# Reordering the loads and the first tiles at the start of a hybrid decoder layer on eight cores

### Which function is being tuned?

```python
h = rmsnorm(x, norm_pre)                         # x: (4, 4096, 2048)
proj = einsum('bsd,de->bse', h, w_in)            # 7168 columns
xa, ga, u, vb, gb, q, gc = split_cols(proj, [1024] * 7)
k_m, v_m = split_cols(rmsnorm(mem, mem_norm) @ w_kv, (1024, 1024))
ya = pool_mixer(xa, pool_w, pool_scale) * silu(ga)
# spatial_gating: vn = layernorm(vb) over 1024 columns, then a causal 128x128 mix per head
yb = spatial_gating(u, vb, sgu_ln_g, sgu_ln_b, sgu_w, sgu_b) * silu(gb)
yc = memory_cross_attention(q, k_m, v_m) * silu(gc)
y = concat([rmsnorm(ya, g_a), rmsnorm(yb, g_b), rmsnorm(yc, g_c)])
out = x + rmsnorm(y @ w_out, norm_post)
```

### What does the change do?

The next stage's first weight page, issued at tile 7 of the loop without a wait of its own, now waits until tile 11 of x has landed. The first part of the v weights waits for tile 0 and the second for tile 1, where all four pages waited for tile 1; the parts behind them have no wait, but stand behind those two in the same queue. Tile 4 is asked for after the third weight part instead of the first, tile 5 after the last instead of the sixth; tiles 6 and 7 follow tile 5. TensorE's order changes: both halves of tiles 0 and 1 are transposed ahead of the first v matmul, and tile 3 takes its first three parts after the others. The layernorm statistics of tiles 0 and 1 are taken with `bn_stats` and `bn_aggr` on VectorE instead of two passes on ScalarE, and their output is written in two halves.

```diff
-    ST_SL = 368
+    ST_SL, ST_BN = 368, ST_SO
@@ load_w
-                         sem=("d_pg%d", "d_ph%d")[i] % p, waits=waits)
+                         sem=("d_pg%d", "d_ph%d")[i] % p, waits=waits[i:i + 1])
...
-        dma_pool(page_bf(p), wp_d[W_INDEX[key]], writes=[b], sem="d_pg%d" % p)
+        dma_pool(page_bf(p), wp_d[W_INDEX[key]], writes=[b], sem="d_pg%d" % p, waits=waits)
...
-    pump(4, waits=[xt_b[1].wtok])
+    pump(1, waits=[xt_b[0].wtok, xt_b[1].wtok])
+    pump(3)
...
+    def v_bn(tt, hf):
+        b = v_bank(tt, hf)
+        stb = Buf("st_bn")
+        ln_half_b[tt, hf] = stb
+        c = ST_BN + 12 * tt + 6 * hf
+        P.op("dve", lambda e: e.bn_stats(out=stat[:, c:c + 6], in_=psb(b)), reads=[bank[b]], writes=[stb])
+
+    def v_bn_end(tt):
+        b = v_bank(tt, 0)
+        s0, s1 = ln_half_b[tt, 0], ln_half_b[tt, 1]
+        c = ST_BN + 12 * tt
+        mv = ST_LH0 + 2 * tt
+        P.op("dve", lambda e: e.bn_aggr(out=stat[:, mv:mv + 2],
+                                        in_=stat[:, c:c + 12].rearrange("p (a s) -> p a s", a=2)),
+             reads=[s0, s1], writes=[s1])
+        rstd_of(sc(mv + 1), sc(mv + 1), s1)
+        for hf in range(2):
+            P.op("dve", lambda e, hf=hf: e.tensor_scalar(out=vn_v(tt)[:, hf * 512:(hf + 1) * 512], in0=psb(b + hf),
+                                                         scalar1=sc(mv), scalar2=sc(mv + 1), op0=ALU.subtract,
+                                                         op1=ALU.mult),
+                 reads=[bank[b + hf], s1], writes=[vn_b[tt]])
+
-    W1, W3, W4 = wbuf(("v", 0, 0)), wbuf(("v", 1, 0)), wbuf(("v", 1, 1))
+    W2, W4 = wbuf(("v", 0, 1)), wbuf(("v", 1, 1))
     x_a(0)
     x_a(1)
+    for hf in range(2):
+        x_pe(0, halves=(hf,))
+        x_pe(1, halves=(hf,))
     x_a(2)
-    x_pe(0, halves=(0,))
-    x_pe(1, halves=(0,))
     x_a(3)
-    x_pe(2, halves=(0,))
-    x_load(4, [W1[0].wtok])
-    x_load(5, [W3[1].wtok])
-    x_load(6, [W4[1].wtok])
+    x_load(4, [W2[0].wtok])
+    x_load(5, [W4[1].wtok])
+    x_load(6)
     x_load(7)
-    x_pe(0, halves=(1,))
-    v_mm(0, 0, 0, 0)
-    v_mm(1, 0, 0, 0)
-    x_pe(3, halves=(0,))
-    v_mm(2, 0, 0, 0)
-    x_pe(1, halves=(1,))
-    v_mm(3, 0, 0, 0)
-    x_pe(2, halves=(1,))
-    v_mm(0, 0, 0, 1)
-    v_mm(1, 0, 0, 1)
-    x_pe(3, halves=(1,))
-    v_mm(2, 0, 0, 1)
-    v_mm(3, 0, 0, 1)
     for part in range(2):
-        for tt in range(4):
-            v_mm(tt, 0, 1, part)
+        v_mm(0, 0, 0, part)
+        v_mm(1, 0, 0, part)
+    x_pe(2)
+    for part in range(2):
+        v_mm(2, 0, 0, part)
+    x_pe(3)
+    for tt in range(3):
+        v_mm(tt, 0, 1, 0)
+    for kh, part in ((0, 0), (0, 1), (1, 0)):
+        v_mm(3, 0, kh, part)
     x_a(4)
-    for tt in range(2):
-        v_ln_half(tt, 0)
+    for tt in range(4):
+        v_mm(tt, 0, 1, 1)
+        if tt < 2:
+            v_bn(tt, 0)
+        else:
+            v_ln_half(tt, 0)
...
-    for tt in range(2, 4):
-        v_ln_half(tt, 0)
...
-    for tt in range(3):
-        v_mm(3, 1, tt // 2, tt % 2)
+    for kh, part in ((0, 0), (0, 1), (1, 0)):
+        v_mm(3, 1, kh, part)
+    for tt in range(2):
+        v_mm(tt, 1, 1, 1)
+        v_bn(tt, 1)
+        v_bn_end(tt)
+    x_a(5)
+    for tt in range(2, 4):
         v_mm(tt, 1, 1, 1)
         v_ln_half(tt, 1)
         v_ln_end(tt)
-        if tt == 1:
-            x_a(5)
-    v_mm(3, 1, 1, 1)
-    v_ln_half(3, 1)
-    v_ln_end(3)
@@ loop over tiles 4 to 15
         if tt == 7:
             sgu_mask()
-            pump(2)
+            pump(1, waits=[xt_b[3].wtok])
+            pump(1)
```

### What did one profiled run look like?

One profiled execution on the slowest core, in us unless ns is written; L12 is line 12 of the kernel. 1 busy time (PEld: TensorE's weight loads), 2 busy tenths in 40 slices (PEclk: granted clock), 3 DMA queues, 4 the chain that ended last, 5 costly groups with the idle time before them and its releaser, 6 DMA issues.

```text
span 1244.6 us, 17796 instructions; the slowest of 8 cores (1241.8 to 1244.6 us)
## 1 busy us (share of the span) xinstructions
PE 1210.0 (97%) x6126; PEld 583.5 (47%) x6248; DVE 488.6 (39%) x784; ACT 476.0 (38%) x895; POOL 216.6 (17%) x206
## 2 busy tenths in 40 slices
PE   6989999999999999999999999999999999999997
PEld 3445444444444455555554444444444444444443
DVE  4367533422323333444443233333332544343434
ACT  4477633322221323222225555555632232222222
POOL 1000001121121011211121111111222222222222
PEclk9999999999999999999999999999999999999998
DMA  9965513653325462645535441452795583544342
GB/s 226 232 190 141 93 62 70 114 97 66 64 59 85 77 103 43 107 83 95 92 66 101 81 85 33 78 90 68 162 211 134 164 276 95 157 148 109 96 108 68
DMA packets 50938, 137.83 MB, mean 111 GB/s; under 512 B 22785, under 2 KB 35201, under 8 KB 37137
## 3 DMA queue, kind: packets, MB, share of 16 engines
q0 software_dynamic: 7632, 50.86, 25.8%
q1 hardware_dynamic: 43218, 85.83, 23.5%
HBM read 153.39 MB, written 29.36 MB: 147 GB/s over the span
## 4 chain that ended last, share of the span: by engine, by line
PE 92%; DMA 4%; issue 1%; DVE 1%; ACT 1%; POOL 0%; DVEq 0%; SPq 0%; ACTq 0%; POOLq 0%
PE ps L280 91%; DMA mem_pages<-w_pages 2%; DMA mem_pages<-x 2%; PE ps L283 1%; ACT mem_pages L1034 0%; ACT mem_pages L392 0%; DVE mem_pages L396 0%; POOL mem_pages L295 0%; ACT L1034 0%; DVE stat L1029 0%; DVE mem_pages L1039 0%; DVE mem_pages L1160 0%; DVE mem_pages L752 0%; ACT stat L257 0%; SPq L292 0%
## 5 line engine op out<-in xcount | busy, mean ns | idle before, releaser
L280 PE MATMUL ps<-mem_pages 128*128 128x512 bf16 (+1 forms) x5662 | 1184.5, 368 | 11.1 <-ACT mem_pages L410 1.9
L280 PEld LDWEIGHTS ps<-mem_pages 128*128 128x128 bf16 x5784 | 557.3, 98 | 622.5 <-issue 14.7
L717 POOL TENSOR_TENSOR mem_pages<-mem_pages 128x512 f32<-128x512 f32 x72 | 91.3, 1268 | 599.7 <-ACT mem_pages L710 597.2
L704 ACT ACTIVATE mem_pages<-mem_pages,small_c 128x512 bf16<-128x512 f32 x96 | 68.8, 716 | 275.7 <-DVE mem_pages L776 148.4
L1134 DVE SCALAR_TENSOR_TENSOR mem_pages<-ps,stat,mem_pages 128x512 f32<-128x512 f32 (+1 forms) x130 | 96.5, 742 | 160.5 <-PE ps L280 131.5
L1142 POOL TENSOR_TENSOR mem_pages<-mem_pages 128x512 f32<-128x512 f32 (+1 forms) x65 | 81.5, 1253 | 249.7 <-ACT jk L1138 249.7
L1138 ACT ACTIVATE jk<-mem_pages 128x512 bf16<-128x512 f32 (+1 forms) x65 | 40.5, 623 | 214.8 <-DVE mem_pages L1134 214.8
L907 DVE TENSOR_TENSOR mem_pages<-mem_pages 128x526 f32<-128x526 f32 (+3 forms) x80 | 56.1, 702 | 100.8 <-ACT mem_pages L901 95.8
L766 DVE TENSOR_TENSOR mem_pages<-ps,mem_pages 128x512 f32<-128x512 f32 x32 | 22.1, 691 | 141.2 <-PE ps L280 141.2
L752 DVE CAST mem_pages<-ps 128x512 bf16<-128x512 f32 (+1 forms) x24 | 14.4, 602 | 124.6 <-PE ps L280 121.4
L736 ACT ACTIVATE mem_pages<-ps 128x512 f32<-128x512 f32 x96 | 54.5, 591 | 22.5 <-PE ps L280 19.1
(11 more groups left out here) (66 smaller groups left out, 438.5 us busy)
## 6 DMA issues: line engine op xcount, KB each, us to landing
mem_pages<-w_pages POOLq DMA_DIRECT2D x44, 1024.0 KB, 14.0
mem_pages<-x SPq DMA_DIRECT2D x32, 1024.0 KB, 9.1
out<-mem_pages SPq DMA_DIRECT2D x15, 1024.0 KB, 6.2
y_scr<-mem_pages SPq DMA_DIRECT2D x96, 128.0 KB, 2.2
mem_pages<-y_scr SPq DMA_DIRECT2D x12, 1024.0 KB, 13.3
mem_pages<-w_pages POOLq DMA_DIRECT2D x8, 512.0 KB, 22.0
mem_pages<-mem SPq DMA_DIRECT2D x2, 1024.0 KB, 6.8
mem_pages<-mem_norm SPq DMA_DIRECT2D x1, 1024.0 KB
```

The lines of the kernel that those rows point to most:

```text
L280: return lambda e: e.matmul(out, lhsT=lhsT, rhs=rhs, start=start, stop=stop)
L704: P.op("act", lambda e: e.activation(out=yv, in_=tmp, func=AF.Copy, scale=gbr[:, c:c + 1]), reads=[tmp_b[i], gbr_b], writes=[ring_b[r]])
L717: P.op("pool", lambda e: e.tensor_tensor(out=accl_v if last else acc, in0=acc, in1=dst, op=ALU.add), reads=[dst_b, acc_b[tb]], writes=[acc ...
```

### What were the times without the change?

| | |
|---|---|
| median of 3 runs | 1245.75 us (1245.52 to 1246.02) |
| profiled execution | 1246.18 us, span of its slowest core 1244.6 us |
| spans of the cores | 1241.8 to 1244.6 us |
| TensorE busy | 1210.0 us, 97% of the span |
| VectorE, ScalarE, GpSimd busy | 488.6, 476.0, 216.6 us |
| chain that ended last | TensorE 92%, transfers 4%, all else 4% |

### What was expected?

Transfers were taken to set the pace in the first 75 us, through weight loads and tile 5's load. Gaps -4.6, early start -1, waits +1 gave -4.6 us: predicted 1241.2 us, range 1237.5 to 1244.8.

### What happened to the run time?

The edit hardly moved the run time (+0.24%).

| | before | after |
|---|---|---|
| median | 1245.85 us (11 runs) | 1248.93 us (11 runs) |
| ratio to before | | 1.0024, 95% interval 1.0013 to 1.0034 |
| profiled execution, span of its slowest core | 1246.18, 1244.6 us | 1248.97, 1246.7 us |
| spans of the cores | 1241.8 to 1244.6 us | 1244.0 to 1246.7 us |

The kernel became slower by 3.1 us, 1.6 to 4.2 us by the interval. One of the runs before and two of those after fell into a slower state of the chip (1311.77, 1393.36 and 1383.28 us); the ratio leaves them out, and the medians of the others lie 2.8 us apart. Of the 2.8 us between the two profiled executions 2.1 us lie in the span and 0.7 us outside of it.

A forecast was written before the change was run, and what follows sets the result against it.

The forecast's parts named there:

- the gaps put down to tile 5's landing: TensorE's gaps behind tile 5, 4.6 us together: tile 5 landing at about 50 us would remove most of them.
- 5.9 us of transfer time: Cost of the next stage's 1.05 MB weight page ahead of tile 5, with transfer engines full at 177 GB/s.
- a help to the third gap: Taking two tiles' statistics out of ScalarE's queue helps the third gap, otherwise off the path; no separate term in the sum.
- the early start: Weights start at tile 0, some 5 us earlier; the first v matmul, then at 22.63 us, gains only 1 us.
- 1 us off again for waits: About 1 us lost in TensorE's waits for weight parts or tile 4, now asked for later.
- The way to the other side: Early weight part delays tile 1 and first v matmul 3 us, tile 4 stalls TensorE 3 us: 1247.2 us; slower 0.09.

### Why was the prediction wrong?

It forecast 1241.2 us, 4.6 us less than before; 1248.93 us came, 3.1 us more.

**The step that failed: the gaps put down to tile 5's landing.** The prediction saw tile 5's load last in the chain of waits, saw three gaps of 1.36, 1.88 and 1.40 us behind it, and took them for its price, -4.6 us in its sum. They are the price of the work on ScalarE and VectorE: for the first gap the layernorm of tiles 0 and 1, then tile 5's square and scaling; for the second the layernorm of tiles 2 and 3 ahead of tile 5's copy; for the third tile 6's square and scaling behind that copy. The trace of before showed it: five of its eight cores did not wait for the landing and had gaps of 0.64, 1.87 and 1.40 us all the same. With the next stage's weight page, which stood ahead of tile 5 in the transfers, held back alone, all eight cores were so, and the time was 0.9997 of before (0.9988 to 1.0007). The transfers did what was forecast of them, but off the path: the page was put at 5.9 us of transfer time, and without it tile 5 landed 5.1 us earlier (51.2 in place of 56.3 us). In the kernel after it landed at 52.8 us, and its square began only at 58.2 us (medians). Of the 4.6 us only the part of the first gap above 0.64 us, 0.7 to 0.9 us on three cores, was the landing's. One reading behind the 5.9 us was loose, without harm: the stretch from 31 to 45 us was called one of weight loads alone, but tile 4's load ended in it at 33.9 us and tile 5's began at 41.75 us; from 34 to 41.75 us the engines moved 172 GB/s, not 177, which makes 6.1 us.

**The main cause of the slower time**: the change made the chain of ScalarE and VectorE behind the begin of the loop over tiles 1.24 us longer, and won nothing ahead of it, where the loop began 0.4 us later. These two parts are shown and make up about half of the loss: the third gap ends 1.5 us later (73.1 in place of 71.6 us, medians of the cores). The rest lies on the slowest core and outside of the spans.

First, the statistics on VectorE made that chain longer. Tile 5's square began 1.99 us after the loop's first matmul in place of 0.75 us, because tile 1's statistics wait on VectorE behind tile 0's normalization; from the loop's begin to the end of the third gap it took 16.89 us on every core, before 15.65 us where no landing was waited for. With the statistics put back on ScalarE alone it took 15.65 us again. (That kernel was still slower as a whole, 1.0038, since in the new order ScalarE then held TensorE up by about 4 us earlier on.) Two other kernels, both with the new loads and the old order of the first matmuls, began the loop at the same time and differed only in the statistics and the order that goes with them; there the third gap ended 1.3 us later with the statistics on VectorE, and the ratios were 1.0035 and 1.0023, the right way, though their intervals overlap. The prediction had the statistics as a help to the third gap and off the path otherwise, so at nothing in its sum; the third gap was 1.40 us in every kernel, and the first grew from 0.64 to 1.88 us.

Second, the early start won nothing. The prediction gave it 1 us of gain and took 1 us off again for waits. The first v matmul did begin 1.5 us earlier (median of the cores, 21.1 in place of 22.7 us), more than the 1 us forecast, and the loop began 0.4 us later (56.2 in place of 55.8 us): 1.9 us were lost on the way, not 1 us, most of it in waits of 0.4 to 2.4 us for the second weight part on seven cores, and of 0.80 us for a copy of tile 2 on all. The early weight part is paid by tiles 2 and 3. In the kernel before, with the page held and the first part asked for at tile 0 and nothing else changed, the loop began at 58.1 us and the time was 1.0032 of before (1.0020 to 1.0044). The new order of TensorE gives this back: with it undone alone the kernel took 1.0035 of before, and the loop began at 58.2 us. But it gives no more than that back, and has waits of its own: with the early part alone undone the loop began at 57.0 us and the time stayed at 1.0026. The early part and the order that goes with it thus cancel each other, less 0.4 us.

A third part is the slowest core alone. In the two traces its third gap ended 2.5 us later (74.6 in place of 72.1 us), 1 us more than the median, and 2.0 of these 2.5 us were there when the loop began: core 7 ran eight v matmuls behind a wait for the second weight part in 3.57 us, where core 4 took 1.89 us. There is one trace of each kernel, so how often this falls to the slowest core is not shown.

A fourth part, 0.6 to 0.7 us, lies between the slowest core's span and the time, and the profile shows nothing of it: the difference of the two is 1.6 us before, 2.2 us after (medians). It was 1.9 us with the load changes alone and with the statistics on ScalarE. What makes it stays open.

**The way to the other side** that the prediction named (the early part delays a tile) was the right kind with the wrong tile: tile 1's landing did not move (11.2 to 13.0 us before, 11.0 to 12.6 us after). Tile 3 began on ScalarE at 19.5 to 20.3 us before, without a wait for its landing, and at 22.6 to 23.8 us after, with one. TensorE did not stall much for tile 4, 0.3 to 0.8 us on four cores. That its 1247.2 us lies nearer to the outcome than the forecast is luck: neither of its stalls of 3 us came, and the 4.6 us that it took off did not either.

The Trainium skill states under "DMA: Bandwidth & Descriptors", section "Queues, rings and completion order", that each transfer engine takes turns, packet by packet, between the queues that have work for it. The runs agree as far as they go: weights and x tiles come by two queues, and with the first weight part asked for among the x loads it landed 1.3 us earlier and tile 3 at least 3.5 us later. That the turns go packet by packet no row here shows.

### What carries over to other kernels?

A load that ends last in the chain of one core may be last by half a microsecond only: look at the other cores, and at what the waiting engine had still to do, before a gap is put down to it. Here, with the transfer engines full, asking earlier for one thing moved the delay to what was asked for beside it, so ask which of the two is used first. Work moved off a busy queue should be followed to the queue that takes it: there it may stand ahead of the one operation that everything waits for.

### What did the runs show of the hardware?

With the page held and the first weight part asked for early in the kernel before, that part was asked for about 4.1 us earlier (when tile 0 had landed, 7.95 us, in place of tile 1, 12.1 us) and landed 1.3 us earlier: the load that waits for it was issued at 21.1 us in place of 22.4 us. Tile 3, asked for at the same time as before, landed at least 3.5 us later (23.4 us, in place of 19.8 us or earlier; all medians of the cores). The transfer engines' share stood at 1.00 to 1.05 on every core in each of three stretches from 12 to 45 us, before and after.

On the slowest core of the kernel after, the second eight v matmuls took 3.57 us, 0.45 us each, like the first eight, after a wait of 1.05 us. That is about twice the 0.24 us of other groups, as at the lower of the two levels of the clock (1.2 GHz); but the column of the granted clock shows 1.00 there. On core 4 of the same execution both groups took 1.89 us, 0.24 us each (the level of 2.4 GHz), though the wait between them was longer:

```profile
21.64 1.89 PE L280 MATMUL ps<-mem_pages 128*128 128x512 bf16 x8 [1.03 <-DMA mem_pages<-w_pages]
...
25.91 1.89 PE L280 MATMUL ps<-mem_pages 128*128 128x512 bf16 x7 [2.38 <-DMA mem_pages<-w_pages]
```

So the group behind this wait cost the slowest core 1.7 us more than core 4; on the other six cores no group behind the first eight ran at 0.45 us each.

In the kernel before with the first part early (and the page held) the granted clock itself shows such a fall. On core 6, behind waits of 3.60 us for tile 2 and 3.02 us for tile 3, it stood at 0.50 from 29.2 to 34.4 us (the level of 1.2 GHz), and four v matmuls took 1.91 us, 0.48 us each:

```profile
29.22 1.01 PE L283 MATMUL ps<-ident,mem_pages 128*128 128x128 bf16 x8 [3.02 <-DVE mem_pages L396]
30.03 1.91 PE L280 MATMUL ps<-mem_pages 128*128 128x512 bf16 x4
```

This core began its loop 3.3 us behind the median, and its span, 1250.4 us, was 3.6 us above the next. One core fell to 0.50 in the same way with all load changes alone and with the old order put back, and was the slowest there too (by 1.0 and 0.4 us); in all three it was the core that waited longest for tile 3 (3.02, 2.02 and 2.31 us). On the other seven cores of these three kernels the clock stayed at 1.00 from 22 to 36 us; in the kernel before, and with the page held alone, no core ran a later group at that pace. In these three a wait for a load was thus paid twice on the core that sets the time. It need not be that core: with the statistics on ScalarE the clock fell to about half on two cores, and the slowest was another.
